# A streaming encoder step on one core: layer 1's expert halves added by TensorE, attention's rotation in place, the overflow table moved

## The chip, the core and the metric

The kernel is one program on one core of a Trainium2 chip. The metric is the device time of one execution in microseconds (us). The core has five engines with their own instruction streams, which meet only at semaphores: TensorE (PE, matrix products into the PSUM banks `ps`), VectorE (DVE), ScalarE (ACT), GpSimd (POOL) and SyncE (SP, whose queue issues most of the loads).

## The reference

384 rows of 1024 are computed: 256 prompt frames and 8 x 16 sample frames. Layer 0 is a gated mixer with a mixture of experts, layer 1 is attention with a mixture of experts. Of attention and the experts this is the core (`gates` is zero but for two of the 16 experts per row):

```
for e in range(N_EXPERTS):
    hdn = jax.nn.silu(t @ w1[e]) * (t @ w3[e])
    y = y + gates[:, e:e + 1] * (hdn @ w2[e])

q_nope = rms_norm(q[..., :NOPE_DIM], q_nope_norm)
q_rope = rope(rms_norm(q[..., NOPE_DIM:], q_rope_norm), pos)

s = (einsum('bqhd,bkhd->bhqk', q_nope, k_nope) + einsum('bqhd,bkd->bhqk', q_rope, k_rope)) * SCALE
p = jax.nn.softmax(where(allowed, s, NEG), axis=-1)
return einsum('bhqk,bkhd->bqhd', p, v)
```

`rope` turns pairs: `x1 cos − x2 sin` and `x1 sin + x2 cos`. Everything is fp32; the norms' gains are inputs.

## The kernel before

The five streams are written out by hand (`moe_tensor`, `moe_vector`, `moe_scalar`, `moe_sync`, `moe_pool` for the experts, `at_tensor`, `at_vector`, `at_scalar`, `at_sync` for attention). The order on an engine is the order of the code, and waits are written beside it (`wait_ge(semaphore, count)`); no scheduler moves anything. The time line of the profiled execution: the mixer to 235 us, the routing of layer 0 to 259, its experts to 549, attention 555 to 755, the output projection and the routing of layer 1 to 803, its experts to 1080, the last sums and stores to 1091.

**Precision.** Large products run with each fp32 operand split in two: a high part (a rounded copy, `..._h`, made by ScalarE) and a low part (the difference, `..._l`, made by VectorE). A product is high x high, low x high and high x low. A 2 MB weight tile of 128 x 4096 costs ScalarE one ACTIVATE (L1087) and VectorE one subtraction (L1092).

**An expert.** `experts()` calls `step(e)` on each engine, for experts 0 to 4, then in a loop of pairs, then for the last one; a table given with it says what else runs after which expert. SyncE loads w1, w3 and w2 of each expert (L770) into six slots; a load waits until TensorE has used what was in the slot (`w_used`). The rows that were routed to an expert (72 in layer 0, 64 in layer 1, rows over that go into an overflow loop) come from DRAM by GpSimd (L874), are turned by TensorE (L1303; for the first two experts they are gathered by products with a 0/1 matrix, L1346) and split (`x_high` L1107, `x_low` L1200). `product_x` fills bank BA (w1) and BB (w3). The hidden rows are then turned (`transpose_hidden`, L1329), split (`hidden_high` L1111, `hidden_low` L1205) and multiplied by w2 in `product_y` (L189, L195), which runs one expert late; the result is copied (L1129) and stored.

**Layer 1.** There the 64 rows' high and low parts are stationary together, 128 columns (L1311, L1315; L1314 is the high x low part), so the upper 64 partitions of BA and BB hold the low rows' contribution. ScalarE copies that half out (L1145, L1150), VectorE adds the two halves (L1217, L1224), ScalarE applies SiLU (L1152), VectorE multiplies by the gate (L1227). Of the expert before last (`SENT`) and the last the results stay on the chip and are spread to the rows by products with 0/1 matrices (`spread_y` L1384, and L1404), since the way over DRAM would end late; VectorE adds the sums to `h` (L1291) and SyncE stores three row tiles of 512 KB.

**The overflow table.** `table_vector` (L990 to L1010, 22 small instructions on VectorE) computes which blocks of rows do not fit; it is read after the last expert.

**Attention.** VectorE norms and rotates queries and keys: `mean_squares` (L1710) and a reciprocal root (L1716) for two halves of the cached keys, `scale_rows` for the norms, `rotate` (L1609 to L1614) and a copy back (L1666). TensorE turns the queries (L2143, order `Q_ORDER`), ScalarE copies them (L1876, L1879). `latent_queries` (L2166) maps the sample queries to the latent space, `new_scores` (L2157, L2158) and `sample_scores(b)` (L2150, L2151) give the scores of the eight sample streams, `unit_products(u)` (L2178) those of three prompt units: unit 0 is 128 queries of eight heads by 128 keys, units 1 and 2 are four heads by 256 keys. A unit's softmax is a maximum (L1768), a subtraction (L1769), one exponential on ScalarE over all heads (L1887), a sum (L1777), a reciprocal and a product (L1779), all on 128 x 1024; its probabilities are turned (`unit_turn`, L2190) and multiplied by the values (`unit_values`, L2201). A loop over the sample streams follows, in which VectorE, ScalarE (L1895, an exponential with an accumulator, one per stream) and TensorE (L2224, L2225, L2239) work on neighbouring streams and the units 1 and 2 are put in between.

## Time and profile before

| | |
|---|---|
| device time, median of 3 runs | 1093.76 us (1092.63 to 1095.35) |
| the profiled execution's own time | 1093.24 us |
| its span, first to last instruction | 1091.5 us |
| mean granted TensorE clock | 0.963 of full speed |
| busy: TensorE | 1007.4 us, 92% of the span |
| busy: VectorE | 784.3 us, 72% |
| busy: ScalarE | 615.5 us, 56% |
| busy: GpSimd | 84.2 us, 8% |
| weight loads of layers 0 and 1 (96 of 2048 KB) | 12.8 and 13.1 us from issue to landing, by the two names |

Busy time is an average over stages with different limits, so the shares say little by themselves. A window of a stage says which engine is full there, and a timeline what a gap waits for. The clock column is what the throttle granted to TensorE: 1.00 is 2.4 GHz, a lower mean says that a part of the window ran at 1.2 GHz.

### The profile page before, as it was taken

The page shows a single profiled execution, that of the slowest core. Times are in us where ns is not written, and L with a number is a line of the kernel's source. Part 1 is how long each engine was busy: PE and PEld are TensorE (multiplying, and loading weights), DVE is VectorE, ACT ScalarE, POOL GpSimd, SP SyncE. Part 2 cuts the span into 40 slices and gives each one's busy share as a digit, 9 for nine tenths or more (in the row PEclk, how much of TensorE's full clock was granted, in tenths as well). Part 3 has the DMA queues.
Part 4 walks back from the last instruction along what each step waited for, and adds up shares of the span by engine and source line. Part 5 has one row for each costly group of instructions (what it writes and reads, how often), then busy time and mean ns, then how long its engine had stood idle before and what let it go on. Part 6 is the DMA issues. An engine that isn't in the chain of part 4 may idle for free.

```text
span 1091.5 us, 13229 instructions
## 1 busy us (share of the span) xinstructions
PE 1007.4 (92%) x4941; PEld 739.6 (68%) x4941; DVE 784.3 (72%) x661; ACT 615.5 (56%) x494; POOL 84.2 (8%) x109
## 2 busy tenths in 40 slices
PE   4999999999899999999979998998998889888887
PEld 4889998787566666666558776876785555555554
DVE  4456645368688888888724648654778999999996
ACT  5237432254577777777523334223537798888980
POOL 5000000004000000000021020000030000000013
PEclk9999999999899999999989999878899999999999
DMA  9442523674799999999284012102659999999974
GB/s 347 156 164 92 209 80 142 250 319 179 273 393 380 405 378 406 380 399 387 100 294 117 1 41 88 67 0 114 272 213 351 385 382 374 386 406 401 413 304 174
DMA packets 56923, 278.95 MB, mean 256 GB/s; under 512 B 6336, under 2 KB 10848, under 8 KB 48288
## 3 DMA queue, kind: packets, MB, share of 16 engines
q1 hardware_dynamic: 45424, 240.21, 57.0%
q0 software_dynamic: 8992, 29.74, 8.1%
q10 hardware_dynamic: 2464, 8.39, 2.0%
q8 instruction: 31, 0.51, 0.2%
q14 instruction: 12, 0.10, 0.0%
HBM read 260.45 MB, written 18.04 MB: 255 GB/s over the span
## 4 chain that ended last, share of the span: by engine, by line
PE 66%; DVE 14%; DMA 7%; issue 7%; ACT 5%; ACTq 0%; DVEq 0%; SPq 0%
PE ps L189 19%; PE ps L195 9%; DMA raw<-in_moe_w_dram 5%; DVE moe_wl L1092 4%; PE ps L527 4%; PE ps L581 4%; PE ps L624 3%; PE ps L2011 3%; PE ps L2036 3%; ACT moe_wh L1087 2%; PE ps L587 2%; PE ps L535 2%; DVE raw_lo L1092 2%; PE ps L631 2%; PE ps L2239 1%
## 5 line engine op out<-in xcount | busy, mean ns | idle before, releaser
L1092 DVE TENSOR_TENSOR raw_lo<-raw,moe_wh 128x4096 fp32r<-128x4096 f32 x48 | 212.1, 4419 | 34.2 <-ACT moe_wh L1087 34.2
L1092 DVE TENSOR_TENSOR moe_wl<-moe_raw,moe_wh 128x4096 fp32r<-128x4096 f32 x48 | 211.9, 4417 | 25.1 <-ACT moe_wh L1087 25.1
L1087 ACT ACTIVATE moe_wh<-raw 128x4096 fp32r<-128x4096 f32 x48 | 173.8, 3621 | 12.9 <-PE ps L2248 5.1
L1087 ACT ACTIVATE moe_wh<-moe_raw 128x4096 fp32r<-128x4096 f32 x48 | 173.8, 3622 | 6.1 <-DMA moe_raw<-in_moe_w_dram 5.9
L189 PE MATMUL ps<-moe_wh,moe_x 128*72 128x512 f32 x512 | 126.9, 401 | 3.1 <-DVE moe_x L1200 2.9
L189 PE MATMUL ps<-moe_wh,moe_hTh 128*72 128x512 f32 (+1 forms) x256 | 83.8, 409 | 27.6 <-DVE moe_hTl L1205 27.0
L189 PEld LDWEIGHTS ps<-moe_wh,moe_x 128*72 128x72 f32 x512 | 72.4, 144 | 47.8 <-DVE moe_x L1200 3.4
L329 DVE TENSOR_TENSOR raw_lo<-raw,gm_wh 128x4096 fp32r<-128x4096 f32 x12 | 53.1, 4425 | 68.7 <-ACT gm_wh L323 66.4
L189 PE MATMUL ps<-moe_wh,moe_hTl 128*72 128x512 f32 (+1 forms) x256 | 82.0, 403 | 0.0
L323 ACT ACTIVATE gm_wh<-raw 128x4096 fp32r<-128x4096 f32 x11 | 39.9, 3628 | 56.8 <-DMA raw<-in_gm_w_out_dram 28.6
L1311 PE MATMUL ps<-moe_wh,moe_x 128*128 128x512 f32 x224 | 60.8, 412 | 10.9 <-DVE moe_x L1200 10.9
L189 PEld LDWEIGHTS ps<-moe_wh,moe_hTh 128*72 128x72 f32 (+1 forms) x256 | 34.0, 143 | 49.2 <-ACT moe_wh L1087 17.0
L1129 ACT ACTIVATE moe_rows<-ps 72x1024 f32<-72x1024 f32 (+1 forms) x30 | 30.6, 1022 | 52.8 <-PE ps L195 52.8
L1311 PEld LDWEIGHTS ps<-moe_wh,moe_x 128*128 128x128 f32 x224 | 40.5, 192 | 24.4 <-issue 9.8
L189 PEld LDWEIGHTS ps<-moe_wh,moe_hTl 128*72 128x72 f32 (+1 forms) x256 | 36.4, 142 | 25.0 <-issue 2.4
L527 PE MATMUL ps<-gm_wh,gm_fx 128*128 128x512 f32 x192 | 47.2, 407 | 2.9 <-ACT gm_wh L316 2.9
L1107 ACT ACTIVATE moe_x<-ps 128x576 fp32r<-128x576 f32 (+1 forms) x32 | 20.0, 626 | 49.4 <-PE ps L1303 26.9
L874 POOL DMA_DIRECT2D moe_rows<-moe_xrows x28 | 14.6, 522 | 407.8 <-PE ps L1303 369.8
L527 PEld LDWEIGHTS ps<-gm_wh,gm_fx 128*128 128x128 f32 x192 | 37.6, 198 | 11.3 <-ACT gm_wh L316 3.3
L581 PE MATMUL ps<-gm_fx,gm_wh 128*128 128x384 f32 x256 | 45.2, 335 | 0.0
L581 PEld LDWEIGHTS ps<-gm_fx,gm_wh 128*128 128x128 f32 x256 | 44.3, 188 | 0.1
L195 PE MATMUL ps<-raw_lo,moe_hTh 128*72 128x512 f32 (+1 forms) x144 | 36.2, 393 | 0.0
(403 smaller groups left out, 1723.3 us busy)
## 6 DMA issues: line engine op xcount, KB each, us to landing
raw<-in_moe_w_dram SPq DMA_DIRECT2D x48, 2048.0 KB, 12.8
moe_raw<-in_moe_w_dram SPq DMA_DIRECT2D x48, 2048.0 KB, 13.1
raw<-in_gm_w_in_dram SPq DMA_DIRECT2D x7, 2048.0 KB, 7.9
raw<-in_gm_w_out_dram SPq DMA_DIRECT2D x4, 2048.0 KB, 7.2
moe_yrows<-moe_rows ACTq DMA_DIRECT2D x16, 288.0 KB
moe_rows<-moe_xrows POOLq DMA_DIRECT2D x14, 288.0 KB, 9.4
moe_rows<-moe_xrows POOLq DMA_DIRECT2D x14, 256.0 KB, 8.8
moe_yrows<-moe_rows ACTq DMA_DIRECT2D x14, 256.0 KB
```

The source lines that it names most:

```text
L189: nc.tensor.matmul(out[c], x(t, k), wh[:, k, c * 512:c * 512 + 512], start=start and k == 0 and x is xh, stop=False)
L195: last = nc.tensor.matmul(out[c], xh(t, k), wl[:, k, c * 512:c * 512 + 512], start=False, stop=stop and k == nk - 1)
L323: nc.scalar.activation(w_gm[s][:], raw[:, s, :], ACT.Copy).then_inc(wh_ready, 1)
L329: nc.vector.tensor_tensor(raw_lo[:, s, :], raw[:, s, :], w_gm[s][:].bitcast(F32), ALU.subtract).then_inc(wl_ready, 1)
L527: nc.tensor.matmul(ps[:, 3 * (m % 2) + t], x_rows(x, k, t), wh[:, k], start=k == 0 and x is xth, stop=False)
L581: nc.tensor.matmul(ps[:, u_bank(c), 0:TOK], wh[:, k, i * P:(i + 1) * P], x[:, k], start=k == 0 and x is xth, stop=False)
L624: nc.tensor.matmul(ps[:, 2 * t + c], x_rows(x, 4 * j + k, t), wh[:, k, c * 512:c * 512 + 512], start=j == 0 and k == 0 and x is uth, stop= ...
L1087: nc.scalar.activation(w_hi[hi][:], w_raw[slot], ACT.Copy).then_inc(wh_ready, 1)
L1092: nc.vector.tensor_tensor(w_lo[slot], w_raw[slot], w_hi[hi][:].bitcast(F32), ALU.subtract).then_inc(wl_ready, 1)
L1311: nc.tensor.matmul(ps[:, bank], x[:, k], wh[:, k], start=k == 0, stop=False)
L2011: last = nc.tensor.matmul(ps[:, 2 + hp // 2, (hp % 2) * KC:(hp % 2 + 1) * KC], w_uk[:, s, hp * P:(hp + 1) * P], cTs[:, b, s], start=s == 0 ...
L2036: last = nc.tensor.matmul(ps[:, 4 + i, 0:n], work[:, 2 + i, k * P:(k + 1) * P], w[:, k], start=k == 0, stop=k == KD - 1)
```

## The change

In layer 1, ScalarE now copies the whole banks BA and BB (128 x 512) to SBUF, and TensorE does with one product what turning and adding did: `fold_hidden` multiplies each 128 columns of the copy by `fold`, a 128 x 64 matrix of two identities one above the other, so that the result is turned and the two halves are summed. SiLU, the gate and the split are done on the turned 128 x 4 x 64 values. Layer 0 keeps its step. The overflow table is split into `table_counts` and `table_blocks`, which run after experts 1 and 2 (layer 0) or 1 and 3 (layer 1). In attention, the gain of the query's rotary part is multiplied into four small tables (`turns`), the rotation works in place, a key half's mean squares come after the queries, a norm's product goes into bank 5, and the orders of queries, latent products, unit 0's turn and values change. The softmax gives the negated maximum to the exponential as its bias, one ACTIVATE per head, and the sum comes from its accumulator. The last expert's w2 product, its copy, the spreading, the last sums and the stores go by column halves.

```diff
 # layer 1's experts: ScalarE
+            def silu_turned(e):
+                a.wait_ge(hT_done, E0 + e + 1)
+                nc.scalar.activation(silt[:, :, 0:cap], turned(0), ACT.Silu).then_inc(silu_done, 1)
+            def folding_step(e, par, m):
+                f = is_first(e)
+                a.wait_ge(w_used, M_MOE[l] + (1 if f else 3 * e))
+                nc.scalar.activation(sil_all[:], ps[:, BA], ACT.Copy).then_inc(halves, 1)
+                moe_split_h(a, l, *([3, 0, 3, 0] if f else [3 * e + 2, 2, 5 if par else 2, m]))
+                a.wait_ge(w_used, M_MOE[l] + (2 if f else 3 * e + 1))
+                nc.scalar.activation(hid_all[:], ps[:, BB], ACT.Copy).then_inc(halves, 1)
...
+                x_high(e + 1, 1 - par)
+                if f:
+                    silu_turned(e)
+                    moe_split_h(a, l, 4, 1, 4, 0)
+                else:
+                    moe_split_h(a, l, 3 * e + 3, 0, 0 if par else 3, m + par)
+                    y_copy(e - 1, 1 - par)
+                    silu_turned(e)
+                    moe_split_h(a, l, 3 * e + 4, 1, 1 if par else 4, m + par)
+                    store_y(e - 1, 1 - par)
 # VectorE
             moe_split_l(v, l, 2, 2, 2)
-            table_vector(v, cap)
+            def hidden_turned(e):
+                v.wait_ge(silu_done, E0 + e + 1)
+                nc.vector.tensor_tensor(hidt[:, :, 0:cap], silt[:, :, 0:cap], turned(1), ALU.mult).then_inc(hid_done, 1)
+                v.wait_ge(hid_done, E0 + e + 1)
+                nc.vector.tensor_copy(hth[:, :, 0:cap], hidt[:, :, 0:cap]).then_inc(hh_ready, 1)
+                v.wait_ge(hh_ready, E0 + e + 1)
+                nc.vector.tensor_tensor(htl[:, :, 0:cap], hidt[:, :, 0:cap], hth[:, :, 0:cap].bitcast(F32), ALU.subtract
+                                        ).then_inc(hl_ready, 1)
+            def folding_step(e, par, m):
+                moe_split_l(v, l, *([3, 0, 3] if is_first(e) else [3 * e + 2, 2, 5 if par else 2]))
+                if is_last(e):
+                    return
+                x_low(e + 1, 1 - par)
...
+                    moe_split_l(v, l, 3 * e + 3, 0, 0 if par else 3)
+                    hidden_turned(e)
+                    moe_split_l(v, l, 3 * e + 4, 1, 1 if par else 4)
-            experts(v, step, {2: keep_rows, 4: lambda: kept_columns(0)} if l else None)
+            experts(v, folding_step if l else step, {1: lambda: table_counts(v, cap), 2: keep_rows, 3: lambda: table_blocks(v, cap),
+                                                    4: lambda: kept_columns(0)} if l else
+                    {1: lambda: table_counts(v, cap), 2: lambda: table_blocks(v, cap)})
 # TensorE
+            def fold_hidden(e):
+                pe.wait_ge(halves, 2 * e + 2)
+                for i, x in enumerate((sil_all, hid_all)):
+                    for k in range(KE):
+                        last = nc.tensor.matmul(turned(i)[:, k], x[:, k * P:(k + 1) * P], fold, start=True, stop=True)
+                last.then_inc(hT_done, 1)
 # the end of layer 1: TensorE
-            product_y(NE - 1, 3 * NE - 1, 2, 5)
+                last_products(0)
                 spread_y(0, 0, 2)
                 for t in range(TILES):
                     spread_y(0, 1, t)
+                last_products(1)
 # the end of layer 1: SyncE's stores
-            for t in range(TILES):
-                sp.wait_ge(combined, TILES + t + 1)
+            for c in range(2):
+                for t in range(TILES):
+                    sp.wait_ge(combined, TILES + c * TILES + t + 1)
...
+                    sp.dma_start(out[:, n], h[:, t, n]).then_inc(out_stored, 16)
 # attention: VectorE
-            dve_link(v, scale_rows(v, q24, NOPE, QK, ast[:, 34:58], g_qr[:]))
+            dve_link(v, scale_rows(v, q24, NOPE, QK, ast[:, 34:58]))
             key_rows(v, 1)
-            mean_squares(v, 1)
...
-            rotate(v, qr_, tmpq, cos3.unsqueeze(2).to_broadcast(shape), sin3.unsqueeze(2).to_broadcast(shape), shape)
-            nc.vector.tensor_copy(qr_, tmpq).then_inc(at_qn, 1)
+            rotate(v, qr_, qr_, c1, s1, c2, s2, shape).then_inc(at_qn, 1)
...
+            mean_squares(v, 1)
             inverse_key_rms(v, 1)
...
-            nc.vector.tensor_tensor(x, x, m.unsqueeze(2).to_broadcast([P, n, (t + 1) * P]), ALU.subtract).then_inc(at_p1, 1)
+            nc.vector.tensor_scalar(m, m, -1.0, None, ALU.mult).then_inc(at_p1, 1)
...
-            dve_link(v, nc.vector.tensor_reduce(s, x, AX.X, ALU.add))
 # attention: ScalarE
-                nc.scalar.activation(p_sb, p_sb, ACT.Exp).then_inc(at_e, 1)
+                for i in range(h1 - h0):
+                    last = nc.scalar.activation(x[:, i], x[:, i], ACT.Exp, bias=rmax[:, i:i + 1], accum_out=rsum[:, i:i + 1])
+                last.then_inc(at_e, 1)
 # attention: TensorE
+            latent_queries()
+            pe.wait_ge(ch_rms, 2)
             unit_products(0)
-            pe.wait_ge(at_qTc, 2)
-            latent_queries()
             pe.wait_ge(at_qTc, TILES)
             pe.wait_ge(qa_copied, 2)
             new_scores()
-            unit_turn(0)
             sample_scores(0)
             sample_scores(1)
-            unit_values(0)
+            unit_turn(0)
```

VectorE at the start of layer 1, before, from the end of the overflow table (`rt_over_table`, 21 more of its instructions stand ahead): the splits (`moe_wl`, `raw_lo`) and, between them, the additions of halves and the gate of expert 0 and the low rows (`moe_x`) of expert 1.

```order
L1008 SCALAR_TENSOR_TENSOR rt_over_table<-const,rt_over_table 1x11
L1010 CAST rt_over_table_i<-rt_over_table 1x23
L1217 TENSOR_TENSOR moe_silu<-ps,moe_silu 64x512
L1092 TENSOR_TENSOR moe_wl<-moe_raw,moe_wh 128x4096
L1224 TENSOR_TENSOR moe_hidden<-ps,moe_hidden 64x512
L1227 TENSOR_TENSOR moe_hidden<-moe_silu,moe_hidden 64x512
L1200 TENSOR_TENSOR moe_x<-ps,moe_x 128x8x64
L1092 TENSOR_TENSOR raw_lo<-raw,moe_wh 128x4096
```

The same stretch after the change, from the low rows of expert 0 on.

```order
L1240 TENSOR_TENSOR moe_x<-ps,moe_x 128x8x64
L1106 TENSOR_TENSOR moe_wl<-moe_raw,moe_wh 128x4096 x2
L1240 TENSOR_TENSOR moe_x<-ps,moe_x 128x8x64
L1272 TENSOR_TENSOR moe_hT<-moe_silT,ps 128x4x64
L1274 CAST moe_hTh<-moe_hT 128x4x64
L1276 TENSOR_TENSOR moe_hTl<-moe_hT,moe_hTh 128x4x64
L1106 TENSOR_TENSOR raw_lo<-raw,moe_wh 128x4096 x2
```

The table is gone from here, the low rows of expert 1 follow the second split directly, and three instructions on turned values stand behind them.

TensorE at the start of layer 1, before: the gather of expert 1's rows (L1346), the product of expert 1 with w1, the turning of expert 0's hidden rows (L1329), the product with w3, and the turning of expert 2's rows (L1303).

```order
L1346 MATMUL ps<-rt_hot,moe_rows 128x64 x24
L1311 MATMUL ps<-moe_wh,moe_x 128x512 x7
L1314 MATMUL ps<-moe_wl,moe_x 64x512 x8
L1315 MATMUL ps<-moe_wh,moe_x 128x512
L1329 MATMUL ps<-const,moe_hidden 128x72 x4
L1311 MATMUL ps<-moe_wh,moe_x 128x512 x7
L1314 MATMUL ps<-moe_wl,moe_x 64x512 x8
L1315 MATMUL ps<-moe_wh,moe_x 128x512
L1303 MATMUL ps<-const,moe_rows 128x72 x8
L189 MATMUL ps<-moe_wh,moe_hTh 64x512 x2
```

The same after.

```order
L1405 MATMUL ps<-rt_hot,moe_rows 128x64 x24
L1417 MATMUL ps<-gain,moe_silu 128x64 x4
L1417 MATMUL ps<-gain,moe_hidden 128x64 x4
L1370 MATMUL ps<-moe_wh,moe_x 128x512 x7
L1373 MATMUL ps<-moe_wl,moe_x 64x512 x8
L1374 MATMUL ps<-moe_wh,moe_x 128x512
L1370 MATMUL ps<-moe_wh,moe_x 128x512 x7
L1373 MATMUL ps<-moe_wl,moe_x 64x512 x8
L1374 MATMUL ps<-moe_wh,moe_x 128x512
```

The turning between the two products is gone; two groups of four fold products stand between the gather and the product of expert 1.

VectorE in attention, before: mean squares of the keys (`at_rinv`), rotation of the queries (`at_q`), copy back, then the reciprocals.

```order
L1740 TENSOR_TENSOR at_kcat<-ps,at_kstat 128x8x64
L1710 TENSOR_SCALAR at_rinv<-ps 128x1024
L1609 TENSOR_TENSOR raw<-at_q,const 128x384
L1610 TENSOR_TENSOR raw<-at_q,const 128x384
L1611 TENSOR_TENSOR at_work<-at_q,const 128x24x16
L1612 TENSOR_TENSOR at_work<-at_q,const 128x24x16
L1613 TENSOR_TENSOR at_work<-at_work,raw 128x24x16
L1614 TENSOR_TENSOR at_work<-at_work,raw 128x24x16
L1666 COPY at_q<-at_work 128x24x32
L1668 TENSOR_SCALAR at_new_rinv<-ps 128x128
L1716 RECIPROCAL at_rinv<-at_rinv 128x1024
L1671 RECIPROCAL at_new_rinv<-at_new_rinv 128x128
```

The same after.

```order
L1843 TENSOR_TENSOR at_kcat<-ps,at_kstat 128x8x64
L1711 TENSOR_TENSOR raw<-at_q,at_turns 128x384
L1712 TENSOR_TENSOR raw<-at_q,at_turns 128x384
L1713 TENSOR_TENSOR at_q<-at_q,at_turns 128x24x16
L1714 TENSOR_TENSOR at_q<-at_q,at_turns 128x24x16
L1715 TENSOR_TENSOR at_q<-at_q,raw 128x24x16
L1716 TENSOR_TENSOR at_q<-at_q,raw 128x24x16
L1770 TENSOR_SCALAR at_new_rinv<-ps 128x128
L1813 TENSOR_SCALAR at_rinv<-ps 128x1024
L1819 RECIPROCAL at_rinv<-at_rinv 128x1024
L1774 RECIPROCAL at_new_rinv<-at_new_rinv 128x128
```

The mean squares stand behind the rotation now, which writes into `at_q` itself.

## Rows read from the trace of the kernel before

**Rows 1.** Windows: us, then busy us (instructions) of each engine, clock, DMA share, GB/s
```profile
310.00:345.00 35.00, 35.00 (x171) 21.93 (x170) 29.97 (x13) 26.23 (x14) 1.04 (x2) 1.00 1.01 392
700.00:755.00 55.00, 49.26 (x236) 40.95 (x237) 27.12 (x59) 14.70 (x42) 0.00 (x0) 0.78 0.00 1
850.00:900.00 50.00, 42.23 (x201) 27.30 (x200) 48.18 (x41) 40.57 (x28) 1.53 (x3) 0.95 1.00 380
946.00:980.00 34.00, 29.04 (x145) 18.72 (x143) 31.77 (x17) 28.84 (x19) 1.02 (x2) 1.00 1.02 397
```

**Rows 2.** Timeline, start of layer 0's experts: start us, us, engine, line, operation, tiles
```profile
267.72 0.15 DVE L990 TENSOR_SCALAR rt_over<-rt_counts 1x16 f32<-1x16 f32 x1
...
273.10 4.40 DVE L1092 TENSOR_TENSOR moe_wl<-moe_raw,moe_wh 128x4096 fp32r<-128x4096 f32 x1
275.92 0.65 ACT L1107 ACTIVATE moe_x<-ps 128x576 fp32r<-128x576 f32 x1 [5.44 <-PE ps L1346]
...
278.03 0.74 DVE L1200 TENSOR_TENSOR moe_x<-ps,moe_x 128x576 fp32r<-128x576 f32 x1
...
278.82 6.35 PE L189 MATMUL ps<-moe_wh,moe_x 128*72 128x512 f32 x16 [2.95 <-DVE moe_x L1200]
```

**Rows 3.** Timeline, start of layer 1's experts
```profile
803.23 1.88 PE L1311 MATMUL ps<-moe_wh,moe_x 128*128 128x512 f32 x7
...
810.71 5.46 PE L1346 MATMUL ps<-rt_hot,moe_rows 128*128 128x64 f32 x48
...
816.21 0.60 ACT L1107 ACTIVATE moe_x<-ps 128x512 fp32r<-128x512 f32 x1 [2.05 <-PE ps L1346]
...
819.07 0.68 DVE L1200 TENSOR_TENSOR moe_x<-ps,moe_x 128x512 fp32r<-128x512 f32 x1
...
819.80 3.18 PE L1311 MATMUL ps<-moe_wh,moe_x 128*128 128x512 f32 x7 [3.62 <-DVE moe_x L1200]
```

**Rows 4.** Timeline of SyncE's queue: weight loads in layer 1
```profile
810.90 18.77 SPq L770 DMA_DIRECT2D moe_raw<-in_moe_w_dram  x3
...
937.71 8.73 SPq L770 DMA_DIRECT2D raw<-in_moe_w_dram  x3
...
1038.00 4.94 SPq L770 DMA_DIRECT2D raw<-in_moe_w_dram  x2
```

**Rows 5.** Timeline, one of layer 1's experts
```profile
914.77 0.68 DVE L1217 TENSOR_TENSOR moe_silu<-ps,moe_silu 64x512 f32<-64x512 f32 x1
...
915.37 0.41 DVE L1205 TENSOR_TENSOR moe_hTl<-ps,moe_hTh 128x256 fp32r<-128x256 f32 x1
...
926.05 0.42 PE L1329 MATMUL ps<-const,moe_hidden 72*128 72x72 f32 x4
```

**Rows 6.** Timeline, attention up to the new scores
```profile
669.48 1.21 DVE L1710 TENSOR_SCALAR at_rinv<-ps 128x1024 f32<-128x1024 f32 x1
...
674.15 0.56 DVE L1666 COPY at_q<-at_work 128x768 f32<-128x768 f32 x1
...
684.16 0.59 PE L2157 MATMUL ps<-at_cTn,at_qa 128*128 128x16 f32 x4 [1.21 <-ACT at_qa L1905]
```

**Rows 7.** Timeline, sample loop of attention with one prompt unit
```profile
698.07 0.52 ACT L1895 ACTIVATE at_q<-at_q,at_sample_stat 128x272 f32<-128x272 f32 x1 [3.18 <-DVE at_sample_stat L1725]
...
698.50 0.19 ACT L1895 ACTIVATION_READ_ACCUMULATOR at_q<-at_q,at_sample_stat 128x1 f32 x1
...
708.58 1.22 DVE L1769 TENSOR_TENSOR at_work<-at_work,at_rmax 128x1024 f32<-128x1024 f32 x1
...
709.84 1.06 ACT L1887 ACTIVATE at_work<-at_work 128x1024 f32<-128x1024 f32 x1 [2.71 <-DVE at_work L1769]
...
711.87 0.66 PE L2224 MATMUL ps<-const,at_q 128*128 128x128 f32 x2 [2.35 <-DVE at_q L1685]
```

**Rows 8.** Timeline, the tail of the kernel
```profile
1081.94 5.31 PE L1404 MATMUL ps<-moe_rows,rt_kept_hot 64*128 64x512 f32 x12
...
1087.28 1.22 DVE L1291 TENSOR_TENSOR h<-h,ps 128x1024 f32<-128x1024 f32 x1 [0.49 <-PE ps L1404]
```

More of the change, by code:

```diff
@@ L1386, in spread_y, with last_products @@
                 return last
-            experts(pe, step, {3: lambda: turn_kept(0)} if l else None)
-            transpose_hidden(NE - 1)
+            def last_products(c):
+                j = 3 * NE - 1
+                pe.wait_ge(hl_ready, E0 + NE)
+                pe.wait_ge(y_out, E0 + NE - 1)
+                wh, wl = moe_w_view(w_hi[2][:], KE), moe_w_view(w_lo[SLOT[l][5]], KE)
+                n = slice(c * 512, c * 512 + 512)
+                pe.wait_ge(wh_ready, m0 + j + 2)
+                for k in range(KE):
+                    nc.tensor.matmul(ps[0:cap, BY + c], hth[:, k, 0:cap], wh[:, k, n], start=k == 0, stop=False)
+                    nc.tensor.matmul(ps[0:cap, BY + c], htl[:, k, 0:cap], wh[:, k, n], start=False, stop=False)
+                pe.wait_ge(wl_ready, m0 + j + 1)
+                for k in range(KE):
+                    last = nc.tensor.matmul(ps[0:cap, BY + c], hth[:, k, 0:cap], wl[:, k, n], start=False, stop=k == KE - 1)
+                last.then_inc(half_y, 1)
+            experts(pe, folding_step if l else step, {3: lambda: turn_kept(0)} if l else None)
+            if not l:
+                transpose_hidden(NE - 1)
             if l:
@@ L1400, in moe_tensor @@
                     spread_y(0, 1, t)
[L1401 to L1406 removed]
+                last_products(1)
+                for c in range(2):
+                    pe.wait_ge(y_out, E0 + NE + c)
+                    for t in range(TILES):
+                        nc.tensor.matmul(ps[:, SPREAD[t][c]], kept_hot[0:cap, 1, t * P:(t + 1) * P].bitcast(F32),
+                                         rows[0:cap, 3, c * 512:c * 512 + 512], start=False, stop=True).then_inc(spread, 1)
             else:
+                product_y(NE - 1, 3 * NE - 1, 2, 5)
                 turn_keys_up(pe)
@@ L1679, in at_vector @@
             scores(v, 0)
+            unit_softmax(v, 0)
             for b in range(DECB):
```

181 lines of the change are left out of this document (105 added, 76 removed).

## The prediction

> **What bounds the kernel now.** I read the windows by stage first, to see which engine is full where, and then the timeline at the places that the diff touches. In layer 0's experts TensorE is busy for the whole of a 35 us window while VectorE has 5 us of it free [rows 1]: two experts pass in it, so VectorE has 2.5 us of slack per expert and only work of TensorE counts. In attention neither engine is full: TensorE is busy 49 of 55 us at a mean granted clock of 0.78 [rows 1], so part of its work runs at 1.2 GHz instead of 2.4, and every gap of TensorE counts. In layer 1's experts VectorE is busy 31.8 of 34 us, and the DMA engines' share is 1.02 at 397 GB/s [rows 1]: two limits lie close together. SyncE issues three weight loads an expert; the groups of three at 937.71 and 1038.00 are six experts apart [rows 4], 16.7 us each. An expert's three loads, its rows in and its rows out are 6.8 MB, which at that pace is 407 GB/s. So what is taken off VectorE there is worth at most what the transfers leave; early in the layer the pace was slower: the three loads from 810.90 took 18.77 us to be issued [rows 4], since the slots they want come free late.
>
> **Layer 0's start.** VectorE works through the overflow table's 22 small instructions from 267.72 until the next split starts at 273.10 [rows 2], 5.4 us, and is late with everything behind it: the low part of the second expert's rows comes at 278.03, though ScalarE wrote its high part at 275.92, in 0.65 us, when the gather ended [rows 2]. With the table gone the low part follows ScalarE at 276.6 and TensorE's gap of 2.95 us falls to about 1.5: −1.45. The products behind that gap take 6.35 us for 16 matmuls [rows 2]; seven such rows at full clock take 1.88 us in layer 1 [rows 3], which would be 4.3 for sixteen, so about 2.0 us are the price of the lower clock. I take it that the shorter gap keeps the clock (−2.0), and that the two pieces of the table, 2.3 and 3.0 us long by its own rows and now behind experts 1 and 2, meet a slack of 2.5 us and cost 1.0 together. Sum −2.5; bounds −1 (gap alone, pieces not hidden) and −4.
>
> **Attention.** Four edits shorten the chain to the first scores. One mean-square pass (1.21 us) and the copy back after the rotation (0.56) leave the chain ahead of the turned queries [rows 6]: −1.7. The four instructions that fold the gain into the rotation table stand where VectorE waits for other work, and cost nothing; if that idle time were gone they would cost 0.6 (four at 0.15, the price of the smallest rows). The query copies on ScalarE queue behind the root of the second key half, since its input now comes after the turned queries, and so the reciprocal of that root starts about 0.9 later; its reader is the sample score, some 10 us on, so I count nothing. With the sample's queries turned first and the latent products ahead of unit 0's, new scores begin near 682.4 instead of 684.16 [rows 6]. Unit 0's turn (eight transposes: 0.84 by the four of [rows 5], about 1.8 at half clock) then stands behind the sample scores, which is worth 1.8 more, and I take 2.4 for work at half clock that goes there if TensorE is not stopped (an estimate: a fifth of what a clock of 0.78 costs in the window behind, below). First sample probabilities: −1.8 −1.8 −2.4 = −6.
>
> In each of the three units the 1.22 us subtraction goes [rows 7], and the sum of the same size; a negation of a 128x4 or 128x8 tile (0.15) comes. ScalarE instead makes four or eight exponentials, one per head, with the sum on the side, where one of 1.06 us stood. No row shows a 128x256 exponential with an accumulator; the nearest is the sample's 128x272, 0.52 us with 0.19 for reading the accumulator behind it [rows 7]. Starts are 0.43 apart, so one head of 256 costs 0.6 at most and four cost 2.4: ScalarE is 1.3 us later, VectorE 1.07 earlier at the subtraction and 1.2 at the sum. Both loop units stop TensorE 2.35 us, waiting for the sample's last step behind the subtraction [rows 7]; that step moves up by 1.07 at least, and the sum no longer delays the next: −2.4 for the two. ScalarE pays from idle time there (2.7 us ahead of its exponential [rows 7]). Against it speaks a rule of the Trainium skill, "ScalarE: Activation LUTs", section "What ACT_TABLE_LOAD costs": an ACTIVATE with a pointer bias has a fixed cost of about 280 ns, and adjacent ones overlap by 93. An estimate by it is 0.4 us for 256 elements, so splitting a 1024-element pass in four costs about 0.6 us without the accumulator; the rows with the accumulator are dearer. By the page ScalarE is 0.6 later in a unit and not 1.3, and the sum is the same, since both fit into its idle time. Attention sums to −6 −2.4, and I take −9 with some clock returned; bounds −3 (only the shorter chain and one unit) and −16 (of 24 us that a mean clock of 0.78 puts at the half level, most of 12 us come back).
>
> **Layer 1's start.** Here too the table's 5.4 us stand ahead of the splits, and the low part of the second expert's rows comes at 819.07 though the high part was written at 816.21 [rows 3]. After the change the second half of the split needs only ScalarE's high part, the low rows can follow at 816.9, and TensorE's fold stands between the gather and the product. A fold is eight fp32 matmuls of 128 stationary columns by 64 moving columns, two passes each (the gather's 24 products are 48 matmuls in the trace). The nearest row is the gather, of that shape: 48 passes in 5.46 us [rows 3], 0.114 a pass, so 1.8 us. The lower bound is the transposes that it replaces, 4 in 0.42 [rows 5], which would be 0.9 for eight; the upper is the large product's 0.27 a matmul (7 in 1.88 [rows 3]), 4.3 for sixteen. I take 1.8: gather ends 816.2, fold 818.0, product at 818.1 and not 819.80, and at full clock its first seven take 1.88 and not 3.18 [rows 3]. The product ends 3.4 us sooner, and with it the slot that the next load waits for [rows 4].
>
> **Layer 1's loop.** Of VectorE go two additions of halves and a gate product (0.68 each, 128x512 being 64 partitions only) and the low part (0.41) [rows 5]; in their place come three instructions of 128x256, each priced as that low part: −2.45 + 1.23 = −1.2 us. The window's 31.8 of 34 [rows 1] are 15.6 in 16.7 us, so 14.4 after. TensorE gets +1.8 −0.42. It has 29.0 of 34 us [rows 1], 14.3 of 16.7: 15.7 with the fold, still under the transfers. ScalarE copies whole banks, 128 partitions by 512, which take 0.60 as its high parts do [rows 3], no more than the halves. So the transfers become the only limit from early on. From 810.90 to 937.71, seven experts, the loads went 18.1 us an expert [rows 4]; at 16.7 they take 117 and not 126.8, 9.9 less at most, of which the start is 3.4. Of the other 6.5 I count 4.6, because from 850 to 900 the DMA share was already 1.00, with 380 GB/s [rows 1], so that part of that stretch cannot be made faster by earlier issue. With the start: −8 when the last load has landed; bounds −3.4 (start alone) and −12 (all of the 9.9, and the 2 that VectorE lags at the end). The table's pieces (2.3 and 3.0) stand behind experts 1 and 3, where VectorE has 16.7 − 14.4 = 2.3 us free: 0.7 of the second does not fit, and is in what I leave out.
>
> **Tail.** The last product is the same work, in two halves. The final adds and transfers go by column halves: the last 1.22 us add [rows 8] becomes 0.65, the last transfer is half as big, and the spreading that stood behind the product (ahead of the 5.31 us [rows 8]) lies between the halves, though TensorE's sum stays the same. I take −2; bounds 0 and −4.
>
> **Sum.** −2.5 −9 −8 −2 = −21.5 from the profiled execution's 1093.24 us (its span is 1091.5, 1.7 lies around it; the median is 1093.76, 0.5 above): 1071.7, or 1072.3 by the median. I say 1072.
>
> **The rivals.** First, the transfers are the wall already: the share of 1.02 speaks for it [rows 1], and VectorE at 93% speaks against. Then layer 1 gives its start (−3.4), attention the shorter chain (−4), layer 0 −1.5 and the tail −1: −10, so 1084. Second, the clock comes back in attention: the mean of 0.78 [rows 1] and the gaps of 2.35 us speak for it. A new wait near 692, between scores that come earlier and a softmax with eight exponentials ahead of the turn, speaks against. Then attention gives 19: −31.5, so 1062. Third, slower: the fold makes TensorE the bound in layer 1. At 14.3 −0.42 + fold it passes the transfers' 16.7 from a fold of 2.8 us on, and ends slower than before from 3.8 us on (0.98 by 15 experts is 14.7, more than the 13.5 that the rest gives). At the upper bound of 4.3 an expert takes 18.2: 22 more, 1102. The gather's 0.114 a pass, of the same shape, speaks against. Fourth, the moved work is hidden or hides nothing: layer 0's gap is set by the gather, layer 1 by transfers, attention by its own chain, each giving under 1 us: 1091.
>
> **How the numbers follow.** Forecast 0.52, transfers as wall 0.26, clock back 0.15, hidden 0.04, fold as bound 0.03. A measurement of this kernel tells about 0.3% (3.3 us) from no change. The range reaches from the second rival's 1062, a little under, to the first rival's 1084: 1061 to 1084 leaves out the two last and the outer half of the first two's own spread, 2 in 10 together. Alone the forecast has 1066 to 1078. Faster by over 0.3%: 0.93; within: 0.04; slower: 0.03.
>
> **What the profile after would show.** Layer 0: TensorE's gap ahead of the second expert about 1.5 us and 16 matmuls in under 4.5. Attention: new scores about 1.8 us, the first sample probabilities about 6 earlier; TensorE's two gaps near 1.1; if they stay over 2, ScalarE's exponentials took the subtraction's place. Layer 1: product of the second expert about 1.7 us earlier, fold near 1.8 us; groups of loads about 16.7 us apart from the third expert on, and VectorE idle for over 1 us an expert. I am wrong if folds take over 2.8 us, if the loads' distance stays above 17, or if TensorE's clock falls at places where it now does not.

## The result, and the profile after

The changed kernel takes **1082.73 us** (median of 4 runs, 1081.14 to 1084.36) where the kernel before takes 1094.15 beside it: ratio 0.990 [0.9875, 0.9925], 11.4 us faster. 22 were forecast. The time lies inside the range, but where the first rival was put (1084), not at the forecast's 1072. The profiled execution took 1081.14 us, its span 1079.5, at a mean granted clock of 0.966.

Windows of the kernel after, by stage (columns as in [rows 1]): layer 0, attention, and two stretches of layer 1's loop.

```profile
core 0: us, PE busy (x) PEld busy (x) DVE busy (x) ACT busy (x) POOL busy (x), PEclk, DMA share, GB/s
310.00:345.00 35.00, 34.40 (x167) 21.30 (x165) 32.95 (x24) 25.47 (x15) 1.04 (x2) 1.00 1.01 385
700.00:755.00 55.00, 51.16 (x245) 38.34 (x246) 26.12 (x55) 22.86 (x54) 0.00 (x0) 0.94 0.20 78
879.00:946.00 67.00, 67.00 (x356) 47.43 (x355) 65.56 (x33) 56.52 (x36) 2.04 (x4) 1.00 1.01 389
946.00:1013.00 67.00, 63.50 (x317) 44.21 (x316) 58.75 (x29) 53.56 (x33) 2.04 (x4) 0.95 1.02 404
```

The attention window's clock rose from 0.78 to 0.94. (The window starts at the same time in both kernels, and 12 us of the next stage have moved into it.) In layer 1 TensorE, with the fold, is now busy for all of one stretch and stopped at times in the next; VectorE is no longer the fullest engine there, and the DMA share is what it was in [rows 1].

TensorE at layer 0's start, kernel after (start, duration, line, operands, count, idle time and its releaser):

```profile
264.69 2.92 PE L189 MATMUL ps<-moe_wh,moe_x 128*72 128x512 f32 x12
...
276.31 5.34 PE L189 MATMUL ps<-moe_wh,moe_x 128*72 128x512 f32 x16 [1.53 <-DVE moe_x L1240]
...
325.28 0.69 PE L189 MATMUL ps<-moe_wh,moe_hTh 128*72 128x512 f32 x2 [0.60 <-DVE moe_hTl L1245]
```

The gap of 2.95 us in [rows 2] is 1.53, as forecast; the products behind it still take 5.34 us and not under 4.5, so the shorter gap kept the clock only in part. The third row is the moved half of the table: VectorE is late with `moe_hTl`, and TensorE stops for 0.60.

Attention, kernel after: TensorE's transposes of the turned queries, the first new scores, and three starts on sample probabilities; then ScalarE's four exponentials of one loop unit.

```profile
671.79 2.82 PE L2251 MATMUL ps<-const,at_q 128*96 128x128 f32 x24
681.00 0.52 PE L2265 MATMUL ps<-at_cTn,at_qa 128*128 128x16 f32 x4
694.88 0.41 PE L2330 MATMUL ps<-const,at_q 128*128 128x128 f32 x2 [0.91 <-DVE at_q L1788]
707.10 0.41 PE L2330 MATMUL ps<-const,at_q 128*128 128x128 f32 x2 [1.29 <-DVE at_q L1788]
728.21 0.41 PE L2330 MATMUL ps<-const,at_q 128*128 128x128 f32 x2 [1.29 <-DVE at_q L1788]
```

```profile
705.09 0.51 ACT L1992 ACTIVATE at_work<-at_work,at_rmax 128x256 f32<-128x256 f32 x1 [1.66 <-DVE at_rmax L1872]
705.50 0.19 ACT L1992 ACTIVATION_READ_ACCUMULATOR at_work<-at_work,at_rmax 128x1 f32 x1
705.59 0.49 ACT L1992 ACTIVATE at_work<-at_work,at_rmax 128x256 f32<-128x256 f32 x1
...
707.06 0.51 ACT L2001 ACTIVATE at_q<-at_q,at_sample_stat 128x272 f32<-128x272 f32 x1
```

The starts to compare are 684.16 in [rows 6] and the loop's in [rows 7]. The two gaps of 2.35 are 1.29. Four exponentials take 2.0 us from the first start to the next instruction, 0.49 apart.

Layer 1's start, kernel after: TensorE's gather, fold (L1417) and product; SyncE's and GpSimd's loads; and what follows.

```profile
799.03 5.46 PE L1405 MATMUL ps<-rt_hot,moe_rows 128*128 128x64 f32 x48
804.33 1.06 PE L1417 MATMUL ps<-gain,moe_silu 128*128 128x64 f32 x8
805.22 1.06 PE L1417 MATMUL ps<-gain,moe_hidden 128*128 128x64 f32 x8
806.09 1.87 PE L1370 MATMUL ps<-moe_wh,moe_x 128*128 128x512 f32 x7
```

```profile
810.05 4.00 SPq L778 DMA_DIRECT2D moe_raw<-in_moe_w_dram  x2
810.69 0.58 POOL L883 DMA_DIRECT2D moe_rows<-moe_xrows  x1 [12.79 <-issue]
811.86 0.52 POOL L883 DMA_DIRECT2D moe_rows<-moe_xrows  x1 [0.59 <-issue]
...
820.07 1.22 PE L1362 MATMUL ps<-const,moe_rows 72*128 72x72 f32 x8 [6.37 <-DMA moe_rows<-moe_xrows]
...
821.03 1.11 PE L189 MATMUL ps<-moe_wh,moe_hTh 128*64 128x512 f32 x2
```

The fold is 1.76 us long (804.33 to 806.09) and the product starts straight behind it, at full clock: 1.87 us for the seven that took 3.18 in [rows 3]. Then TensorE stops for **6.37 us**, where the kernel before had no stop at all: expert 2's rows have not come. Behind the stop two matmuls take 1.11 us instead of 0.62. The chain of waits shows what the rows had waited for:

```profile
796.95 12.43 DMA moe_xrows<-moe_rows,rt_dst_i
...
810.69 9.33 DMA moe_rows<-moe_xrows
820.02 0.04 issue
820.07 1.22 PE ps L1362 x8
821.29 5.70 PE ps L189 x16
```

GpSimd can read the rows back only when the scatter that writes them has landed. No edit touches it: GpSimd issues the first load 19.2 us behind the layer's first product in both kernels (822.40 for 803.23 before, 810.69 for 791.54 after). What has changed is who comes first: a weight load, now freed 3.6 us earlier in the layer, is issued at 810.05, ahead of the rows at 810.69. The DMA issues of that moment, before (822 to 825 us) and after (810 to 813 us):

```profile
moe_rows<-moe_xrows POOLq DMA_DIRECT2D x2, 256.0 KB, 3.7
```

```profile
moe_raw<-in_moe_w_dram SPq DMA_DIRECT2D x1, 2048.0 KB, 9.4
moe_rows<-moe_xrows POOLq DMA_DIRECT2D x2, 256.0 KB, 11.1
```

The last column is the median time from issue to landing, here of two loads, the rows of experts 2 and 3: 256 KB take 3.7 us with no weight load just ahead, 11.1 behind one. The load that TensorE waits for, expert 2's, took 3.5 before and 9.3 after. The Trainium skill, "DMA: Bandwidth & Descriptors", section "Issuing engines are not separate DMA queues", says that transfers issued from other engines share the same sixteen DMA engines and interleave. The trace agrees: GpSimd's own queue did not keep its small load from taking 9.3 us instead of 3.5.

SyncE's groups of weight loads, kernel after (as [rows 4]):

```profile
799.22 14.84 SPq L778 DMA_DIRECT2D moe_raw<-in_moe_w_dram  x3
828.86 9.53 SPq L778 DMA_DIRECT2D raw<-in_moe_w_dram  x3
...
1024.69 5.85 SPq L778 DMA_DIRECT2D raw<-in_moe_w_dram  x2
```

From 828.86 to 1024.69 are twelve experts, 16.3 us each; the same groups before went from 835.39 to 1038.00, 16.9 each. But issue is not landing. A load issued at 828.86 needs 9.6 us and one at 1024.69 needs 18.3; before, 10.2 and 15.7. Counted by landings an expert took (1038.00 + 15.7 − 835.39 − 10.2) / 12 = 17.3 us before and (1024.69 + 18.3 − 828.86 − 9.6) / 12 = 17.0 after.

What each stage adds to the lead of the kernel after, from the two traces (minus is time gained):

| stage | forecast | trace |
|---|---|---|
| ahead of any changed instruction | 0 | −1.1 |
| layer 0's start, with the moved table | −2.5 | −1.6 |
| layer 0's end | 0 | +1.4 |
| attention | −9 | −10.8 |
| routing | 0 | +0.3 |
| layer 1, to its last load's landing (1058.6 → 1047.9) | −8 | **+1.0** |
| from there to the end (32.9 → 31.6) | −2 | −1.3 |
| sum | −21.5 | −12.1 |

### The profile page after: what moved, and what is told of

Read it like the earlier page. It is cut to its first block, busy times and chain, and to the rows that moved or that the text cites. A ratio compares the mean times of both kernels' runs of the same rounds, so it can differ in the third digit from the quotient of the medians.

```text
span 1079.5 us, 13548 instructions
## 1 busy us (share of the span) xinstructions
PE 1021.9 (95%) x5133; PEld 759.1 (70%) x5133; DVE 760.5 (70%) x648; ACT 605.3 (56%) x508; POOL 82.3 (8%) x109
## 4 chain that ended last, share of the span: by engine, by line
PE 65%; issue 16%; DMA 7%; DVE 7%; ACT 3%; POOL 1%; ACTq 0%; SPq 0%; POOLq 0%; DVEq 0%
PE ps L189 19%; PE ps L195 9%; PE ps L527 4%; PE ps L581 4%; DMA moe_raw<-in_moe_w_dram 4%; PE ps L1373 3%; PE ps L1370 3%; PE ps L624 3%; PE ps L2142 3%; PE ps L587 2%; PE ps L535 2%; PE ps L631 2%; PE ps L2117 1%; PE ps L1417 1%; ACT moe_wh L1101 1%
## 5 line engine op out<-in xcount | busy, mean ns | idle before, releaser
L189 PE MATMUL ps<-moe_wh,moe_hTh 128*72 128x512 f32 (+1 forms) x248 | 80.8, 408 | 3.2 <-DVE moe_hTl L1245 3.2
L189 PE MATMUL ps<-moe_wh,moe_hTl 128*72 128x512 f32 (+1 forms) x248 | 78.9, 400 | 0.0
L1370 PEld LDWEIGHTS ps<-moe_wh,moe_x 128*128 128x128 f32 x224 | 43.2, 199 | 15.1 <-issue 3.9
L527 PEld LDWEIGHTS ps<-gm_wh,gm_fx 128*128 128x128 f32 x192 | 36.9, 194 | 11.1 <-ACT gm_wh L316 3.3
L1373 PE MATMUL ps<-moe_wl,moe_x 128*64 128x512 f32 x136 | 34.8, 398 | 0.0
```

The costliest lines, as they stand in the source:

```text
L189: nc.tensor.matmul(out[c], x(t, k), wh[:, k, c * 512:c * 512 + 512], start=start and k == 0 and x is xh, stop=False)
L527: nc.tensor.matmul(ps[:, 3 * (m % 2) + t], x_rows(x, k, t), wh[:, k], start=k == 0 and x is xth, stop=False)
L1370: nc.tensor.matmul(ps[:, bank], x[:, k], wh[:, k], start=k == 0, stop=False)
L1373: nc.tensor.matmul(ps[0:cap, bank], xh[:, k], wl[:, k], start=False, stop=False)
```

## The experiments

Two theories were tested. **The new wait**: layer 1's gain is lost because expert 2's rows land late, so an order that lets them land, or gives TensorE other work meanwhile, brings it back. **The wall**: the transfers of layer 1 run at a pace that no earlier start shortens. For attention the rivals were the shorter chain and the returned clock. All ratios are against the kernel before, run beside each; all times are medians, and differences are between medians unless an interval is named.

**y_first**: expert 1 of layer 1 does expert 0's last product before it turns expert 2's rows.

```diff
-                else:
+                elif not isinstance(e, int) or e > 1:
                     transpose_x(e + 1, 1 - par)
                 if not f:
                     product_y(e - 1, 3 * e + 1, 1, 4 if par else 1)
+                if isinstance(e, int) and e == 1:
+                    transpose_x(e + 1, 1 - par)
```

> The changed kernel (1082.7 us) with one order on TensorE swapped in layer 1's second step: expert 0's w2 product runs ahead of the turning of expert 2's rows. Rows theory (the 6.37 us wait for those rows, and the lower clock behind it, swallow what the start of layer 1 gained): the wait is under 1 us, the w1 product of expert 2 starts 5 to 7 us earlier, and the time falls by 5 to 10 us, to 1073 to 1078. Transfer theory (the weight transfers set layer 1's end whatever TensorE does at its start): the wait goes, but the last loads land within 2 us of before and the time stays within 2.5 us, 1080 to 1085.

Measured: 1078.25 us (1073.26 to 1079.51), ratio 0.9844 [0.9816, 0.9871]: 4.5 us under the changed kernel, and the intervals do not meet. TensorE after the edit:

```profile
813.45 0.62 PE L189 MATMUL ps<-moe_wh,moe_hTh 128*64 128x512 f32 x2
...
820.63 0.72 PE L1362 MATMUL ps<-const,moe_rows 72*128 72x72 f32 x8 [1.48 <-DMA moe_rows<-moe_xrows]
```

The product runs at full clock while the rows land, and 1.48 of the 6.37 us are left (under 1 was expected). The wait cost time; it was not slack.

**rows_ahead**: in layer 1, SyncE holds expert 3's weight loads back until expert 2's rows are there.

```diff
             for e in range(2, 5):
+                if l and e == 3:
+                    sp.wait_ge(x_loaded[0], 128)
                 of_expert(e, e % 2)
```

> The changed kernel, in which SyncE waits with the loads of expert 3's w1 and w3 until expert 2's rows have landed, so that these rows don't share the queues. If the rows are late because two 2 MB loads were issued just ahead of them (8 to 9 us from issue to landing, where before 3.5 were enough): they land after some 4 us, TensorE's wait falls from 6.4 to under 2.5 us. The time: with the transfers as the limit from there on, the loads that are held back by 4 us eat most of it, within 2.5 us of 1082.7. If TensorE's start set the end: 4 to 6 faster.

Measured: 1077.66 us (1073.57 to 1079.92), 0.9859 [0.9836, 0.9882], 5.1 under the changed kernel, every run below its fastest. That is what the expectation gave if TensorE's start set the end, and not what it gave for the transfers as the limit. TensorE stops for 0.63 us:

```profile
812.68 0.98 SPq L778 DMA_DIRECT2D moe_raw<-in_moe_w_dram  x2
...
812.71 0.72 PE L1364 MATMUL ps<-const,moe_rows 72*128 72x72 f32 x8 [0.63 <-DMA moe_rows<-moe_xrows]
```

Nothing but the order of the transfers is different, and the rows land in 3.5 us again. Counted from the layer's first product (789.93 here, 791.54 in the changed kernel), the weight load starts 4.2 us later and the rows land 5.7 sooner: what the delay costs is less than what the rows give. The 0.63 that is left is what the earlier TensorE alone makes of the rows' fixed time; the rest of the 6.37 was the load ahead of them.

**both_orders**: the two edits together.

> The two repairs of layer 1's start together: expert 0's w2 product ahead of the turning of expert 2's rows (alone 1078.3 us), and expert 3's loads held until those rows have landed (alone 1077.7). If both repair the same wait and the transfers are the limit behind it, they don't add: 1076 to 1079. If each brings something of its own, 4 us more: 1073 to 1074. If the later loads now cost what the w2 product would have hidden: 1079 to 1082.

Measured: 1075.8 us (1073.69 to 1078.38), 0.9849 [0.9827, 0.9871], the lowest median. TensorE does not wait for rows at all. The two edits give 4.5 and 5.1 alone and 6.9 together (by the ratios 6.1, 4.5 and 5.6, and the three intervals overlap): they don't add up, as two cures of one wait should not. What is left to the forecast's 1072 is not that wait. In the three traces without the long stop, layer 1 gains 2.6, 4.8 and 3.4 us from its first product to its last load's landing, where 8 were forecast, and an expert takes 17.1, 16.7 and 16.9 us by landings, hardly less than the changed kernel's 17.0.

**double_fold**: every matmul of the fold is issued twice; the result is the same.

```diff
                     for k in range(KE):
+                        nc.tensor.matmul(turned(i)[:, k], x[:, k * P:(k + 1) * P], fold, start=True, stop=True)
                         last = nc.tensor.matmul(turned(i)[:, k], x[:, k * P:(k + 1) * P], fold, start=True, stop=True)
```

> The changed kernel with every fold product done twice (same result): 1.9 us more of TensorE per expert, 16 times. If TensorE bounds layer 1's loop after the change: 26 to 30 us slower, 1109 to 1113. If the weight transfers do (TensorE 15.3 us an expert, loads 16.3 on the mean of the layer): 4 to 14 slower, 1087 to 1097. If TensorE has slack throughout: within 2 us.

Measured: 1090.73 us (1087.2 to 1093.32), 0.9958 [0.9937, 0.9978]: 8 us for about 1.8 us more of TensorE in each of 16 experts, 28 in all. The other 20 disappear in two ways. First, stops are filled. The long one is gone, since the product and with it the weight load come later, behind expert 2's rows:

```profile
812.84 0.58 POOL L883 DMA_DIRECT2D moe_rows<-moe_xrows  x1 [12.70 <-issue]
814.04 0.33 SPq L778 DMA_DIRECT2D moe_raw<-in_moe_w_dram  x1
```

From 793 to 1052 us TensorE is busy for all of 259 us; in the changed kernel it stood for 11.7 of the first 259 us of the layer. Second, its granted clock there is 1.00 and not 0.96, which is worth up to 10 us (an estimate: 0.04 of 259). In the loop:

```profile
879.00:946.00 67.00, 67.00 (x377) 48.91 (x376) 61.25 (x31) 53.66 (x32) 2.04 (x4) 1.00 1.02 398
```

TensorE's groups of loads are 17.1 us apart (twelve experts from 823.79 to 1028.80), and ScalarE waits for no weight load: with this fold TensorE sets the pace. With the fold as it is, TensorE needs 15.3 us in such a stretch (the groups at 880.33, 895.71, 910.89 and 926.25 in the kernel after) but the layer does 17.0. Against both_orders, which has no long stop either, the longer folds cost 15 us.

**more_bytes**: each of layer 1's experts 4 to 15 also loads 458 KB, into rows that nothing reads; TensorE's wait ahead of the turning counts them too.

```diff
+                if l and not isinstance(e, int):
+                    g.dma_start(rows[CAP:P, par::2, :], xrows[0:2 * (P - CAP), :].rearrange("(p a) n -> p a n", a=2)).then_inc(x_loaded[par], 16)
...
-                pe.wait_ge(x_loaded[par], 112 * l + 8 * (e - par))
+                pe.wait_ge(x_loaded[par], 96 + 16 * (e - par) if l else 8 * (e - par))
```

> The changed kernel (1082.7 us), with 458 KB more loaded with the rows of each of layer 1's experts 4 to 15, into rows that nothing reads: 5.5 MB. Transfer theory (from the third expert on the weight transfers, 17.0 us an expert, set layer 1's pace): 5.5 MB at 400 GB/s are 13.8 us, so 9 to 15 slower, 1092 to 1098. Engine theory (TensorE with 15.3 us an expert and its short stops set the pace): under 4 slower, below 1087.

Measured: 1112.71 us (1108.54 to 1115.38), 1.0176 [1.0138, 1.0214]: 30 us more than the changed kernel. Loads go from 18.3 and 19.1 us to 27 (DMA issues from 860 to 1040 us, after and with the edit):

```profile
raw<-in_moe_w_dram SPq DMA_DIRECT2D x17, 2048.0 KB, 18.3
moe_raw<-in_moe_w_dram SPq DMA_DIRECT2D x15, 2048.0 KB, 19.1
```

```profile
raw<-in_moe_w_dram SPq DMA_DIRECT2D x14, 2048.0 KB, 26.9
moe_raw<-in_moe_w_dram SPq DMA_DIRECT2D x14, 2048.0 KB, 27.1
```

Bytes that no engine works on make the layer longer, so the transfers set its pace. The size lies outside both expectations (9 to 15, and under 4). It is not a wait for the new loads: TensorE stops for rows once, 6.7 us at the layer's start, as in the changed kernel. What grows is ScalarE's wait for weight loads, from 21.1 us over the layer to 56.8. At the pace of 400 GB/s that the changed kernel shows from 850 to 1040 us, the added 5.5 MB are 14 us; but with them the queues move only 369 GB/s there, at a DMA share of 1.02 (1.01 without), and the 87 MB of these twelve experts take some 18 us more at the lower rate (an estimate). Why the rate falls stays open.

**attention_only** and **experts_only**: the kernel before with only the attention edits, and the changed kernel without them.

> The kernel before with the attention part of the change alone; experts, table and tail as before. By the two traces attention's 10.8 us are nearly the whole gain: 1082 to 1085, as fast as the whole change. By the prediction's sizes (attention -9, the experts and the tail -12.5): 1084 to 1086, and 11 slower than a whole change that does what was forecast; then the experts' part has to show as a gain beside it.

> The changed kernel without its attention part, which is that of the kernel before; experts, tables and tail are changed. Forecast's sizes (layer 0 -2.5, layer 1 -8, tail -2): 1081 to 1082. By the traces (layer 0 -1.6, layer 1 from +1 to 0, tail -1, so that the wait for expert 2's rows and the transfers take the rest): 1091 to 1093, at most 3 faster than the kernel before, and the wait of about 6 us stands in its trace.

Measured: attention_only 1084.09 us (1082.52 to 1087.08), 0.9897 [0.9866, 0.9928], −9.8 us; experts_only 1090.74 (1087.62 to 1095.01), 0.9975 [0.9957, 0.9992], −3. They add up to the whole change's −11.4 within the intervals. Attention did nearly all of it, and both expert layers and the tail gave 3 us (1 to 5 by the interval) where 12.5 were forecast. experts_only has the same stop, in another place of the span:

```profile
833.39 1.22 PE L1362 MATMUL ps<-const,moe_rows 72*128 72x72 f32 x8 [7.14 <-DMA moe_rows<-moe_xrows]
```

**one_exp**: the changed kernel with the softmax of before (subtraction, one exponential, sum), all else kept.

```diff
-            nc.vector.tensor_scalar(m, m, -1.0, None, ALU.mult).then_inc(at_p1, 1)
+            nc.vector.tensor_tensor(x, x, m.unsqueeze(2).to_broadcast([P, n, (t + 1) * P]), ALU.subtract).then_inc(at_p1, 1)
...
+            dve_link(v, nc.vector.tensor_reduce(s, x, AX.X, ALU.add))
...
-                for i in range(h1 - h0):
-                    last = nc.scalar.activation(x[:, i], x[:, i], ACT.Exp, bias=rmax[:, i:i + 1], accum_out=rsum[:, i:i + 1])
-                last.then_inc(at_e, 1)
+                nc.scalar.activation(p_sb, p_sb, ACT.Exp).then_inc(at_e, 1)
```

> The changed kernel with the old softmax of the prompt units (subtraction, one exponential over all heads, sum on VectorE); the other edits of attention stay. By the prediction's term: the two gaps of TensorE in the loop are 2.4 instead of 1.3 us and unit 0 is 1 later, 3 to 4 us slower without the clock. With the clock, as the trace shows it (1.2 GHz for 10 to 13 us behind each gap over 2 us before, none behind the gaps of 1.3 us now): 7 to 10 slower, 1090 to 1093.

Measured: 1092.33 us (1087.81 to 1096.29), 0.9987 [0.9965, 1.0009]: 9.6 us over the changed kernel. TensorE's gaps of the loop are back, and so is the low clock (window 700 to 755 us):

```profile
710.82 0.66 PE L2327 MATMUL ps<-const,at_q 128*128 128x128 f32 x2 [2.36 <-DVE at_q L1788]
738.27 0.41 PE L2327 MATMUL ps<-const,at_q 128*128 128x128 f32 x2 [2.36 <-DVE at_q L1788]
```

```profile
700.00:755.00 55.00, 49.47 (x236) 40.50 (x236) 28.25 (x60) 15.29 (x39) 0.00 (x0) 0.81 0.03 6
```

The two gaps are 2.1 us longer than after the change. The other 7 us fit the lower clock: a mean of 0.81 and not 0.94 over 55 us is 14 us more at 1.2 GHz, up to 7 of delay (an estimate).

**table_back**: layer 1's overflow table goes back ahead of the experts.

> The changed kernel with layer 1's overflow table back at the layer's start, ahead of the experts (layer 0 keeps it moved). Rows theory: expert 1's products begin some 2 us later, the wait for expert 2's rows shrinks by as much, and the time stays within 1.5 us of 1082.7. The prediction's own step (the start is carried to the end): 2 to 4 us slower, 1085 to 1087.

Measured: 1080.42 us (1077.48 to 1083.65), 0.9876 [0.9849, 0.9903], the same as the changed kernel within the intervals. Expert 1's products do not begin 2 us later, as the expectation took it: the first comes 14.66 us behind the layer's first product (805.08 for 790.42), with the table moved 14.55. The table runs mostly while ScalarE still makes the high part of the first split, and the 1.4 us by which it delays the split are hidden by the gather and the fold. So moving it is worth nothing here.

**tail_only**: the kernel before with the last expert's column halves.

> The kernel before with the tail of the change alone (last product, copy, spreading, sums and stores by column halves). Prediction's term: 2 us faster, 1092. By the two traces (from the landing of the last load to the end 32.9 us before, 31.6 after): 1 to 1.5 faster. If the halves bring nothing because TensorE's sum stays: within 0.5 us of the kernel before.

Measured: 1095.86 us (1092.15 to 1102.06), 1.0018 [0.9997, 1.004]. No gain: −2 was forecast.

## Why the prediction was right or wrong

**Layer 0's start (−2.5): right.** The trace has −1.6: the gap went to 1.5 as said, the products kept half of what the clock cost, and the table's second piece cost 0.9 of the lead, 0.6 of it in the stop shown, where 1.0 was set aside. The +1.4 at the layer's end is nobody's term: a gap of 2.56 us stands there in both kernels, and only after the change do slow matmuls follow it (1.13 and 1.05 us a pair, then 0.62). Why is not settled; a clock that falls where it did not was one of the prediction's signs of being wrong.

**Attention (−9): the sum came out, its parts did not.** It is −10.8 in the trace and −9.8 alone. Turned queries came 1.7 us sooner and new scores 1.9, as forecast. The first sample probabilities came 4.2 and not 6 sooner: VectorE, busy with unit 0's softmax, stopped TensorE for 0.91 us just there. And part of the 4.2 is only order, since unit 0's product with the values, ahead of this point before, stands behind it after; when the second stream's probabilities are turned (702.10 for 705.81) the lead is 2.5. The loop gave the rest, 8.3, where 2.4 plus "some clock" was said. The two gaps went to 1.29 (1.1 forecast), which is 2.1; most of the other 6 is the clock. The window from 664 to 769 us before, after, and in one_exp:

```profile
664.00:769.00 105.00, 94.62 (x469) 75.85 (x468) 62.69 (x99) 37.14 (x64) 0.00 (x0) 0.84 0.23 90
664.00:769.00 105.00, 95.82 (x513) 73.98 (x511) 64.85 (x100) 45.44 (x100) 0.00 (x0) 0.93 0.34 134
664.00:769.00 105.00, 94.88 (x467) 74.13 (x466) 61.17 (x96) 35.80 (x62) 0.00 (x0) 0.84 0.25 97
```

A mean of 0.84 is 34 us at 1.2 GHz, one of 0.93 is 15: up to 9 us of delay less (an estimate). In one_exp, which keeps the shorter chain, attention gains 0.1 us: it is 1.8 ahead of the kernel before at the start (548.90 for 550.72) and 2.0 at the last stream (742.71 for 744.67). So the −6 that was put on the chain was worth nothing without the softmax edit, and the sum was right in good part by luck; the second rival had the mechanism, at about half of its 19. Whether the softmax edit alone would do it is not tested. Unlike what one_exp's expectation says, the clock did not stay up behind both short gaps: behind the second it is 0.50 from 730 to 736 us. The exponentials were priced well: 2.0 us for four, 2.4 taken as upper end. The prediction's estimate by the Trainium skill, "ScalarE: Activation LUTs", section "What ACT_TABLE_LOAD costs", 0.4 for one without the accumulator, was lower than the 0.49 measured between starts with it.

**Layer 1's start: right in itself.** The fold was priced 1.8 and took 1.76; the product came 2.0 us sooner (1.7 forecast), and the load behind it 3.6 (3.4 forecast). But the table, which the prediction put first there, has no part in it, as table_back shows; what is left is that the additions of halves no longer stand ahead of the low rows.

**The step that failed is the next: "The product ends 3.4 us sooner, and with it the slot that the next load waits for", counted as 3.4 us at the layer's end.** The prediction followed TensorE and SyncE's queue, and never asked about GpSimd's: expert 2's rows hang on the scatter, whose time no edit moves. Before, they landed at 825.9, 3.2 us ahead of their use at 829.15. TensorE came sooner relative to the scatter, and the weight loads passed the rows on top of it. The stop of 6.37 us and the slow matmuls behind it (5.70 us for sixteen, about 3.7 at full clock) cost more than the start had gained: the group of loads at 828.86 is only 6.5 us ahead of before, when the layer had entered 11.7 ahead. y_first, rows_ahead and both_orders show it: without the long stop the kernel takes 1076 to 1078. double_fold shows it from the other side: with TensorE 1.8 us later the rows come first again. The stop is about half of what layer 1 lacks, for without it the layer gains 2.6 to 4.8 of the 8.

**The loop (4.6 of the −8): its pace was read from the wrong times.** "at 16.7 they take 117 and not 126.8" took the distance of issues for that of transfers. The same seven experts, from the first group of loads on, take 127.0 us after (799.22 to 926.25), and 121.8 in both_orders (797.60 to 919.42), without the stop. By landings the pace was 17.3 us an expert before and is 17.0 after. Those 0.3, over twelve experts, are 3.6 us, and they only make good what the start had lost: the lead is 11.7 us at the layer's first product, 7.1 when the load issued at 828.86 has landed and 10.7 when that of 1024.69 has. VectorE's work did shrink as priced, but the transfers lay just behind it. ScalarE's waits for weight loads over layer 1, before and after:

```profile
ACT moe_wh L1087 <- DMA raw<-in_moe_w_dram: 2.9, 3, 1.2
ACT moe_wh L1087 <- DMA moe_raw<-in_moe_w_dram: 2.0, 4, 0.9
```

```profile
ACT moe_wh L1101 <- DMA moe_raw<-in_moe_w_dram: 12.5, 11, 1.9
ACT moe_wh L1101 <- DMA raw<-in_moe_w_dram: 8.6, 11, 1.4
```

(Total, times, longest.) Waits of 4.9 us in 7 places became 21.1 in 22. That is the first rival, the transfers as the wall, true of the loop but not of attention, which gave what was forecast and more. The third rival, the fold as bound, needed a fold of 2.8 us. By its sum a fold of 3.6 makes an expert 17.5 us (14.3 − 0.42 + 3.6); double_fold has 17.1, with TensorE never stopped. So the rival's mechanism is real at that length, but the fold took 1.76.

**Tail (−2): not confirmed.** The trace has −1.3, and tail_only measures none.

## What to carry to other kernels

When a change brings one engine forward, list everything else that the next step waits for, on every queue, and ask which of it is tied to something that did not move; here a scatter and two 256 KB loads behind it undid a gain that was otherwise priced to 0.3 us. Where a stop of TensorE is followed by the lower clock, price what follows too: in attention gaps shorter by 2 us came with over 9. Test the terms of a sum one by one even where the sum is right, as attention's was. Measure the pace of a load-bound loop from landing to landing, for issues can draw closer while the transfers only queue longer. A small load that is needed soon should be issued ahead of large ones, even if that makes the large ones late.

## What the runs showed of the hardware that was not expected

- Two 256 KB loads from GpSimd took 3.5 and 3.8 us with no 2 MB load issued just ahead, and 9.3 and 12.9 when one was issued 0.6 us ahead of the first and the next 3.0 behind it.
- Holding 2 MB loads back by 4.2 us, counted from the layer's first product, made the kernel 5.1 us faster.
- 28 us of additional work on TensorE cost 8 us: it stood for none of 259 us instead of 11.7, and its mean granted clock there was 1.00 instead of 0.96 (double_fold).
- In attention two gaps of TensorE shortened by 1.07 us each came with 9.6 us of kernel time (one_exp), the granted clock of the window being 0.94 with the short gaps and 0.81 with the long ones.
- 458 KB more per expert cost 2.5 us, which is 183 GB/s: with them the queues moved 369 GB/s in all and not 400, at a DMA share of 1.02 and 1.01; the reason is open.
- After the same gap of 2.56 us at layer 0's end the clock fell in one kernel and not in the other; after the two gaps of 1.29 in attention it stayed up once and fell once.
